# One decoder layer with 32 experts: the experts' weight slabs multiplied unsplit, in two column halves of TensorE, both products of one half ahead of both of the other

**Profile.** How to read it: one execution, slowest core, us unless ns; L and a number is a source line. 1 busy time by engine, 2 the same in 40 slices (tenths; PEclk the granted TensorE clock), 3 DMA queues, 4 the chain that set the end, 5 groups by cost and what they waited for, 6 DMA issues and landing times.

```text
span 1523.9 us, 17344 instructions
## 1 busy us (share of the span) xinstructions
PE 1470.5 (96%) x6721; PEld 1074.2 (70%) x6721; DVE 1201.9 (79%) x1246; ACT 1028.8 (68%) x1068; POOL 194.1 (13%) x102
## 2 busy tenths in 40 slices
PE   5999999999969999999999999999999999999997
PEld 4877799888756676667666767666767666666665
DVE  4767577777668888888888888888888888888886
ACT  4655566365446777777777777777777777777774
POOL 2000001221201111111112111112111112111111
PEclk9999999999979999999999999999999999999998
DMA  8443354343548999999999999999999999999994
GB/s 256 166 140 123 114 185 177 121 164 101 182 165 295 375 394 386 386 388 383 373 382 389 390 395 384 370 382 392 388 386 388 376 379 386 387 389 381 377 373 178
DMA packets 136521, 470.38 MB, mean 309 GB/s; under 512 B 7540, under 2 KB 7616, under 8 KB 136368
## 3 DMA queue, kind: packets, MB, share of 16 engines
q1 hardware_dynamic: 134736, 464.02, 81.8%
q0 software_dynamic: 1696, 5.17, 1.3%
HBM read 468.12 MB, written 1.05 MB: 308 GB/s over the span
## 4 chain that ended last, share of the span: by engine, by line
PE 79%; DMA 9%; DVE 7%; ACT 3%; issue 2%; POOL 1%; DVEq 0%; SPq 0%; ACTq 0%
PE pt L1015 27%; PE pt L1010 17%; PE pu L646 15%; DMA work<-in_w_gate_up 7%; PE pu L684 5%; PE pu L986 3%; PE pt L1028 2%; DVE w_lo L1906 2%; PE pb L956 2%; DMA work<-in_w_down 1%; PE pt L710 1%; PE pb L1049 1%; PE pa L1041 1%; DVE deep_lo L1906 1%; ACT w_hi L1388 1%
## 5 line engine op out<-in xcount | busy, mean ns | idle before, releaser
L1906 DVE TENSOR_TENSOR w_lo<-raw,w_hi 128x2048 fp32r<-128x2048 f32 x142 | 323.3, 2285 | 52.3 <-ACT w_hi L1388 52.2
L1388 ACT ACTIVATE w_hi<-raw 128x2048 fp32r<-128x2048 f32 x142 | 269.8, 1911 | 42.4 <-DMA raw<-in_w_gate_up 29.7
L1015 PE MATMUL pt<-w_hi,part_b 128*128 128x512 f32 x576 | 246.7, 428 | 0.0
L1010 PE MATMUL pt<-raw,part_b 128*128 128x512 f32 x512 | 240.4, 592 | 0.0
L1015 PE MATMUL pt<-w_lo,part_b 128*128 128x512 f32 x576 | 225.4, 391 | 0.0
L625 POOL TENSOR_TENSOR w_lo<-work,w_hi 128x2048 fp32r<-128x2048 f32 x24 | 109.7, 4571 | 705.7 <-ACT w_hi L1388 705.7
L646 PE MATMUL pu<-w_hi,part_a 128*128 128x512 f32 x512 | 169.7, 404 | 7.3 <-DVE w_lo L1504 5.4
L1504 DVE TENSOR_TENSOR w_lo<-raw,w_hi 128x2048 fp32r<-128x2048 f32 x56 | 128.7, 2317 | 49.0 <-ACT w_hi L1133 49.0
L1010 PEld LDWEIGHTS pt<-raw,part_b 128*128 128x128 f32 x512 | 96.8, 189 | 82.2 <-issue 76.7
L1911 DVE TENSOR_TENSOR summed<-pt,other_half 64x512 f32<-64x512 f32 x128 | 88.2, 689 | 65.7 <-ACT other_half L1398 64.4
L1015 PEld LDWEIGHTS pt<-w_lo,part_b 128*128 128x128 f32 x576 | 108.4, 188 | 31.5 <-issue 11.5
(11 more groups left out here) (304 smaller groups left out, 2658.1 us busy)
## 6 DMA issues: line engine op xcount, KB each, us to landing
raw<-in_w_gate_up SPq DMA_DIRECT2D x192, 1024.0 KB, 10.1
raw<-in_w_down SPq DMA_DIRECT2D x64, 1024.0 KB, 11.4
raw<-in_w_in SPq DMA_DIRECT2D x40, 1024.0 KB, 5.1
gate_s<-in_w_gate_up SPq DMA_DIRECT2D x32, 1024.0 KB, 10.1
work<-in_w_gate_up SPq DMA_DIRECT2D x32, 1024.0 KB, 11.5
gate_s<-in_w_down SPq DMA_DIRECT2D x32, 1024.0 KB, 11.3
work<-in_w_down SPq DMA_DIRECT2D x32, 1024.0 KB, 8.7
raw<-in_w_o_ssd SPq DMA_DIRECT2D x8, 1024.0 KB, 5.1
```

The lines of the kernel that those rows point to most:

```text
L1010: mm = pe.matmul(pt[:, b, :], operand[:, k, :].bitcast(F32), in_rows[slot_of(s)][:, kk, N * b:N * (b + 1)], start=opens, stop=last and kk ...
L1015: mm = pe.matmul(pt[:, b, :], operand[:, k, :], ring[q].rearrange("p a n -> p (a n)")[:, cols], start=opens and part == 0, stop=last and k ...
L1388: act.activation(ring_hi[ring_of(to, s)], slots[slot_of(s)], ACT.Copy).then_inc(hi_ready, 1)
L1906: dve.tensor_tensor(ring_lo[q], slots[slot_of(s)], ring_hi[q], ALU.subtract).then_inc(lo_ready, 1)
```

**Old kernel.**

- Time, median of 3: 1526.23 us
- The profiled execution's own time: 1525.65 us
- Its span: 1523.9 us
- PE (TensorE) busy: 1470.5 us, 96%
- DVE (VectorE) busy: 1201.9 us, 79%
- ACT (ScalarE) busy: 1028.8 us, 68%
- POOL (GpSimd) busy: 194.1 us, 13%
- HBM read: 468.12 MB
- Chain that ended last: PE 79%, DMA 9%, DVE 7%, ACT 3%, issue 2%
- First product of the first expert on the chain: 463.20 us
- TensorE's last slab products end on the chain: 1512.03 us
- Granted TensorE clock, mean: 0.989

**Reference program.**

```python
def expert_block(args):                      # 32 experts, 4 per token
    xblk, e = args
    gu = jnp.matmul(xblk, w_gate_up[e]) + b_gate_up[e]      # 1024 -> 2048
    g = jnp.minimum(gu[:, 0::2], SWIGLU_LIMIT)
    u = jnp.clip(gu[:, 1::2], -SWIGLU_LIMIT, SWIGLU_LIMIT)
    act = (u + 1.0) * (g * jax.nn.sigmoid(SWIGLU_ALPHA * g))
    return jnp.matmul(act, w_down[e]) + b_down[e]           # 1024 -> 1024
# out[token] += gate * expert_block(token)
```

**Change tried.** All 12 slabs are now float32 products of the raw slab. There are 12 slots, one for each slab of an expert, made of the space that the ring and the split buffers left; a slot is loaded again when the same slab's products of the expert before are done. Each product has a stationary operand of 64 columns, and the two halves of the slab's columns (b = 0, 1) go to output partitions 0 to 63 and 64 to 127 of one bank. The order within a slab is b outer, kk inner. The splits, the copies of the other half and the sums are gone, the gather sums both parts in one accumulation, and the combine works by 64-row halves.

```diff
-SLOTS = 6
-NATIVES = (0, 4, 8)
...
+        slots = [raw[:, RAW, :, :], raw[:, LAST[0], :, :], gate_s[:, :, :].rearrange("p t (k n) -> p (t k) n", n=N),
+                 raw[:, LAST[1], :, :], raw[:, LAST[2], :, :]]
+        slots += [freed[:, RING * part + q, :, :] for q in LAST for part in range(2)] + [w(H2, 2048, 4)]
...
+                for s in range(SLABS):
+                    if first:
+                        first_free(s)
                     else:
-                        sp.wait_ge(lo_ready, low_through(i, j, held))
+                        for b in range(2):
+                            sp.wait_ge(tile_done[b], done_through(i, j - 1, s))
+                    sp.dma_start(in_rows[s], expert_slab_source(e, s)).then_inc(slot_in[s], 16)
...
-                def slab(s, operand, first, done=None):
-
+                def slab(s, operand):
+
+                    bank = (j + s // 4) % 2
+                    pe.wait_ge(slot_in[s], loads_of(i, j, s))
                     for b in range(2):
...
                         for kk in range(2):
-                            k = 2 * ROW_BLOCKS[s % 4] + kk
...
-                            if is_native(s):
-                                mm = pe.matmul(pt[:, b, :], operand[:, k, :].bitcast(F32), in_rows[slot_of(s)][:, kk, N * b:N * (b + 1)],
-                                               start=opens, stop=last and kk == 1)
-                            else:
-                                q = ring_of(j, s)
-                                for part, ring in enumerate((ring_hi, ring_lo)):
-                                    mm = pe.matmul(pt[:, b, :], operand[:, k, :], ring[q].rearrange("p a n -> p (a n)")[:, cols],
-                                                   start=opens and part == 0, stop=last and kk == 1 and part == 1)
...
+                            k = 2 * (s % 4) + kk
+                            mm = pe.matmul(pt[ROWS * b:ROWS * (b + 1), bank, :], operand[:, k, :], in_rows[s][:, kk, N * b:N * (b + 1)],
+                                           start=s == 8 and kk == 0, stop=s % 4 == 3 and kk == 1, skip_group_check=True)
+                            if kk == 1:
+                                mm.then_inc(tile_done[b], 1)
...
             def combine(i, j):
...
-                    for hf in range(2):
-                        for part in range(2):
-                            mm = pe.matmul(pu[:, 2 * t + hf, :], p_rt[:, (j - 1) % 2, P * t:P * (t + 1)],
-                                           d_parts[:, part, N * hf:N * (hf + 1)], start=False, stop=True,
-                                           skip_group_check=True)
-                    mm.then_inc(combined, 1)
+                    for part in range(2):
+                        for b in range(2):
+                            rows = slice(ROWS * b, ROWS * (b + 1))
+                            mm = pe.matmul(pu[:, 2 * t + b, :], p_rt[rows, (j - 1) % 2, P * t:P * (t + 1)],
+                                           d_parts[rows, part, 0:N], start=False, stop=True, skip_group_check=True)
+                            if part == 1:
+                                mm.then_inc(combined[b], 1)
...
-                hi_part(j, 5)
-                hi_part(j, 6)
-                half(0, 0)
-                half(0, 1)
+                one_hot_turned()
+                sigmoid(0)
+                turned_act(0)
...
-                lo_part(j, 5)
-                summing(0, 0)
-                summing(0, 1)
+                clamps(0)
```

More of the change, by code:

```diff
@@ L82 @@
 MIXER_SLABS = FIRST_SLAB[-1] + 2
+LAST = [g % RAW for g in range(MIXER_SLABS - RAW, MIXER_SLABS)]
+RAW_SLOTS = {LAST[0]: 1, LAST[1]: 3, LAST[2]: 4}
 LAST_WOS = FIRST_SLAB[INDEX[("wos", 0)]] + 6
@@ L197, in sem, with at_end @@
             return ctx.enter_context(nc.semaphore(name))
+        def at_end():
+            return (nc.sbuf_base + 31) // 32 * 32
         raw = sb("raw", [P, RAW + 1, 4, N])
+        parts_at = at_end()
         w_hi = sb("w_hi", [P, RING, 4, N], F32R)
@@ L258, in decoder_layer @@
         pb = ctx.enter_context(nc.psum_tensor("pb", [P, N], F32))
-        slot_in = [sem(f"slot_in{i}") for i in range(SLOTS)]
-        raw_in = slot_in[:RAW]
+        slot_in = [sem(f"slot_in{i}") for i in range(SLABS)]
+        raw_in = [slot_in[RAW_SLOTS[q]] for q in range(RAW)]
         x_in = [sem(f"x_in{t}") for t in range(NT)]
@@ L276, in decoder_layer @@
         slab_used = sem("slab_used")
+        tile_done = [sem(f"tile_done{b}") for b in range(2)]
         consts = sem("consts")
@@ L373, in decoder_layer @@
         at_out = sem("at_out")
[L374 to L378, removed]
+        act_turned = sem("act_turned")
         d_hi = sem("d_hi")
         d_lo = sem("d_lo")
-        combined = sem("combined")
+        combined = [sem(f"combined{b}") for b in range(2)]
         final = sem("final")
@@ L422, in decoder_layer, with done_through @@
         narrow_t = dtb[0:64, 0:4, :].rearrange("p a b -> p (a b)")
-        slots = [raw[:, q, :, :] for q in range(RAW + 1)] + [gate_s[:, :, :].rearrange("p t (k n) -> p (t k) n", n=N), w(H2, 2048, 4)]
+        slots = [raw[:, RAW, :, :], raw[:, LAST[0], :, :], gate_s[:, :, :].rearrange("p t (k n) -> p (t k) n", n=N),
+                 raw[:, LAST[1], :, :], raw[:, LAST[2], :, :]]
+        slots += [freed[:, RING * part + q, :, :] for q in LAST for part in range(2)] + [w(H2, 2048, 4)]
         in_rows = [a.rearrange("p (k u) n -> p k (u n)", k=2) for a in slots]
         def loads_of(i, j, s):
[L430 to L449, removed]
+            before = sum(len(range(q, MIXER_SLABS, RAW)) for q in range(RAW) if RAW_SLOTS[q] == s)
+            return i * (16 * TURNED) + 16 * (before + j + 1)
+        def done_through(i, j, s):
+            return i * (TURNED * SLABS) + (j * SLABS + s + 1)
         slot = sb("slot", [P, NT, TABLE])
         gate = sb("gate", [P, NT, TABLE])
-        esel = sb("esel", [64, TABLE])
+        esel = sb("esel", [P, TABLE])
         count = sb("count", [P, EXPERTS])
@@ L478, in _, with first_free, expert @@
                     g += 1
[L480 to L487, removed]
-                    else:
-                        sp.wait_ge(lo_ready, low_through(i, j, held))
[L490 to L501, removed]
+            def first_free(s):
+                if s == 0:
+                    sp.wait_ge(turn_out, TURNS[("z", G - 1)] + 2)
+                elif s == 2:
+                    sp.wait_ge(mixed_ready, 2)
+                elif s in (1, 3, 4):
+                    sp.wait_ge(lo_ready, MIXER_SLABS - RAW + 1 + (1, 3, 4).index(s))
+                elif s < 11:
+                    sp.wait_ge(slab_used, MIXER_SLABS - RAW + 1 + (s - 5) // 2)
+                else:
+                    sp.wait_ge(turn_out, len(TURN_SPLIT))
+                    sp.wait_ge(h2_split, NT)
+            def expert(i, j, e, first=False):
+                for s in range(SLABS):
+                    if first:
+                        first_free(s)
+                    else:
+                        for b in range(2):
+                            sp.wait_ge(tile_done[b], done_through(i, j - 1, s))
+                    sp.dma_start(in_rows[s], expert_slab_source(e, s)).then_inc(slot_in[s], 16)
             for e in range(EXPERTS):
-                expert(*divmod(e, TURNED), e)
+                expert(*divmod(e, TURNED), e, e == 0)
             sp.wait_ge(tables, 2)
@@ L605, in _ @@
             pool.dma_start(br_row[:, :], b_router.partition_broadcast(P).rearrange("p a d -> p (a d)")).then_inc(route_in, 16)
-            pool.memset(b_gu[2 * EXPERTS:P, :].bitcast(F32), 0.0).then_inc(cleared, 1)
-            for i in range(2):
-                pool.dma_start(work[32 * i:32 * i + 32, BRAW:BRAW + 2048], b_gate_up[0]).then_inc(bias_in, 16)
+            halves = b_gate_up[0].rearrange("e (u b n) -> b e u n", u=2, b=2)
+            for i in range(4):
+                pool.dma_start(work[32 * i:32 * i + 32, BRAW:BRAW + D].rearrange("e (u n) -> e u n", u=2), halves[i // 2]).then_inc(bias_in, 16)
             for i in range(4):
@@ L614, in _ @@
             pool.wait_ge(turn_out, TURNS["mixed"] + 4)
-            pool.wait_ge(cleared, 1)
-            pool.memset(p_rt[:, 1, :].bitcast(F32), 0.0).then_inc(cleared, 1)
-            pool.wait_ge(cleared, 2)
             pool.memset(b_sel[:, :].bitcast(F32), 0.0).then_inc(cleared, 1)
[L620 to L637, removed]
         @block.tensor
@@ L955, in gather @@
                     for t in range(NT):
[L956 to L959, removed]
+                        mm = pe.matmul(dst, h2s[part][:, t, P * c:P * (c + 1)], p_tr[:, buf, t, :, :].rearrange("p e r -> p (e r)"),
+                                       start=part == 0 and t == 0, stop=part == 1 and t == NT - 1)
                 return mm
@@ L1021, in opening @@
-                def opening(u):
-                    def first(b):
-                        if u == 0:
```

(149 more changed lines are left out.)

187 lines of the change are left out of this document (48 added, 139 removed).

**Outcome.** Change in run time: -5.6%.

The changed kernel takes 1441.19 us (median of 4 runs, 1440.72 to 1442.42) against 1526.86 us of the kernel before on the same chip: a ratio of 0.9437, 95% interval 0.9421 to 0.9454. The forecast was 1435 us, with a range of 1405 to 1515. The profiled execution's span went from 1523.9 to 1439.0 us.

The account below looks back on a forecast made before the run. The prediction took the loads to bound the changed kernel at 30.9 us per expert: 31 x 30.9 us give 958 us, last slab near 1421, about 10 us after it, 1432 us; predicted 1435 us, range 1405 to 1515.

Parts of the forecast that it names:

- Overlap of the column halves: In the changed kernel's experts, products on different column halves overlap: 20.6 us of slabs per expert, against 41.3 one after another.
- forecast for that case: Without any overlap of column halves, 46 us per expert in the changed kernel, about 1940 us in all.
- a rival: Products hold back the other half's: 6 of 8 instruction times per slab, 35.5 us per expert, 1606 us; slower overall 0.17.
- TensorE's time: Per expert of the changed kernel: 20.6 us of slabs and about 4.5 us of small products, 25 us.
- The loads' rate: In the changed kernel's experts, loads set the pace at about 405 to 410 GB/s: 30.9 us per expert.
- the lower rate: Loads in the changed kernel's experts held at 386 GB/s: 1482 us; no chance of its own given.
- The head start: Twelve slots let the first expert load in the 77 GB/s stretch, all in SBUF when products start at about 461 us.
- The end: Last slab lands near 1421 us; about 10 us of last products, combine and store follow.
- a sum of 1432: Whole changed kernel: 31 x 30.9 us give 958 us, last slab near 1421, about 10 us behind it: 1432 us.
- TensorE paces the kernel before, with 2 us to spare: In the experts' part before the change, TensorE set the pace, about 2 us per expert before the loads would.

**Why the prediction came out right, and where steps of it were wrong.**

**The main cause.** Two limits of nearly the same length stood side by side in the kernel before: TensorE, busy 595 of 600 us (about 32.3 us per expert), and the loads, 12.58 MB per expert at an average of 385 GB/s (32.7 us). The change lowered both. TensorE's own pace fell to 26.4 us per expert, and the loads run at a steady 409 GB/s, 30.8 us per expert. The loads set the pace of the changed kernel: with half of each load alone it took 1317.94 us instead of 1441.19. The higher rate is some 61 us over 402.7 MB (1046 - 985). Another 15 us are the twelve slots' head start, since with six slots it took 1456.01 us. The other 9 us of the 84.9 are not assigned one by one. That TensorE's part had to fall too is read from its busy time and was not tried by itself. Why the loads' rate no longer dips is open; the last part of this section says what the runs exclude.

**Overlap of the column halves: right.** The forecast took it from a small case in the trace before, 8 instructions of 128 columns in 0.49 us. At 512 columns a slab takes 1.77 us. With both halves sent to one half of the array it took 3.43 us, and the kernel 1967.23 us. Without the overlap the change would have been a loss of 440 us (forecast for that case: about 1940 us). In the kernel before, an unsplit slab took 3.44 us at full width (twice 1.72) and a split one 1.84, so it is the overlap that makes unsplit slabs cheap enough. The forecast also named a rival: that a product holds back the other half's behind it, which would have made about 2.6 us of a slab and 1606 us in all; it didn't occur. The Trainium skill ("TensorE: Matmul & The Clock Gate", "The mechanism") has matmuls start and end strictly in program order, with no reordering. In that order two products of one half ahead of two of the other would take the rival's 2.6 us, so by the slab's 1.77 us this trace doesn't bear it out for column halves.

**The order: nearly nothing.** The two halves alternating took 1440.44 us at full loads. At TensorE's own pace, with half loads, it is worth 7.7 us (1310.24 against 1317.94), 0.24 us per expert.

**TensorE's time: sized well.** Forecast 25 us per expert (20.6 for the slabs, 4.5 beside them); measured 26.0 and 26.4 (21.2 and about 5). It has about 4.4 us to spare under the loads, so the miss costs nothing, except at the end.

**The loads' rate: the right number, and in part luck.** I took 405 to 410 GB/s from a stretch in which nothing dipped, and not the average of 386, by which the sum would have been 1482 us. The reason I gave was that slots came free in time in that stretch. The trace doesn't show this to be the difference: in the dip at 921 to 925 us two more loads were issued by 922.6 and stood behind the one being moved, and its packets themselves took longer. So nothing at hand said that the dips would go with this change; that they went was luck. The forecast named the lower rate as a rival, and its 1482 us lay inside the range. The Trainium skill ("DMA: Bandwidth & Descriptors", "Measured") gives 341 GB/s for 1 MB and 425 for 16 MB, for loads issued from GpSimd; 409 for a stream of 1 MB loads issued from SyncE lies between them.

**The head start: right in outcome, not in place.** I expected the first expert's further slabs to load in 440 to 460 us, where the kernel before moved 77 GB/s. That stretch still moved only 85. Eleven of the twelve loads were issued before 432 us and used the stretches ahead of it (352 GB/s instead of 263 in 420 to 440 us). All slabs were there when the products began at 460.32.

**The end: mis-sized.** I expected the last slab near 1421 us and 10 us behind it. It landed near 1426, since the last two loads ran below the full rate (193 GB/s in 1422 to 1424 us, 84 in the next two). The slab that TensorE waited for until 1421.25 was the third from last; 7.1 us of products followed to 1428.39, and then 10.6 us to the end at 1439.0. So 5 us later and 3 us longer than forecast explain 1439 against a sum of 1432.

**"TensorE paces the kernel before, with 2 us to spare": wrong.** The chain of waits was all TensorE for whole experts, and TensorE was 99% busy. Yet with four products fewer per expert (0.92 us) the kernel before took the same time (0.9994), with VectorE's low parts halved 0.9977 of it, with both of these together 0.9976. In each of those traces the chain led somewhere else and was just as long. What stayed was the loads' average of 382 to 383 GB/s. The loads had no 2 us to spare: at the rate that they really had they took as long as TensorE. The forecast didn't need this step, because after the change the loads bind either way; a forecast of a smaller change to the kernel before would have failed by it.

**What makes the dips: open.** They have a fixed place. Taken from the packets in the traces: of an expert's 12 loads in the kernel before, the sixth took 3.6 to 4.2 us from its first packet to its last in each of the experts 2 to 31, the fifth 2.6 to 3.3, and the last six of the twelve at most 2.75; at 409 GB/s a load takes 2.56. Of the sixth loads' packets, 32% took over 200 ns, where the median of all packets is 159. The sixth load alone is 1.4 of the 1.9 us per expert by which the loads were slower. In the changed kernel the fifth and sixth took 2.65 us at most, and with six slots 2.7. The runs exclude four reasons. It is not the number of slots (six slots in the changed kernel: 408 GB/s). It is not ScalarE and VectorE being busy (the changed kernel with work of nearly that size beside it: 409 GB/s, 1440.22 us). It is not the traffic of GpSimd's split, which ran from 929.75 to 934.30 us with the loads at 410 to 423 GB/s, while the dip was at 921 to 925. And with 4% of TensorE's time free the dips stayed (383 GB/s).

What also went with the change is the way in which slots are given back. Before, a slot was given back by a split that stood in the program order of ScalarE, VectorE or GpSimd, and the loads were issued unevenly; after, TensorE gives each back as it goes. The issue of loads, before and then after (SP timeline, start, length, loads issued in it):

```profile
902.95 10.82 SPq L498 DMA_DIRECT2D raw<-in_w_gate_up  x4
913.88 0.87 SPq L498 DMA_DIRECT2D gate_s<-in_w_gate_up  x1
916.41 0.37 SPq L498 DMA_DIRECT2D work<-in_w_gate_up  x1
920.00 2.56 SPq L498 DMA_DIRECT2D raw<-in_w_gate_up  x2
```

```profile
898.44 7.26 SPq L445 DMA_DIRECT2D freed<-in_w_gate_up  x3
905.79 8.21 SPq L445 DMA_DIRECT2D freed<-in_w_down  x3
```

That this makes the dips is not shown, and the queue speaks against the simplest form of it: the slow load is the one issued at 916.41, its packets ran from 921.4 to 925.0, and the two loads of the row at 920.00 stood behind it by 922.6, so the queue was not empty. TensorE's float32r products, the load order, the three-in-twelve mix of slabs, and splits that read the slots beside the loads also went with the change and were not tried one by one.

**What to carry to other kernels.**

When the chain of waits is all one engine and the loads' rate is close under its best, look at the rate in short slices and ask whether it dips below its best: a chain of waits names one path, and others of the same length may stand behind it. The best rate of an undisturbed stretch is what the loads can reach; whether a change reaches it is a guess as long as the cause of the dips is unknown, and the forecast should carry the average rate as a rival. Trading ScalarE and VectorE work for slower products on TensorE pays when the stationary operand is only 64 columns wide, because two products on different column halves share the array's time; check first that the trace holds a small case of it. Deepening the buffers here bought only the head start, not the rate.

**What the runs showed of the hardware.**

- Column halves overlap almost fully in either order: 8 instructions of 512 columns in 1.77 us against 3.43 on one half. Alternating halves gain 0.24 us per expert of 12 slabs at TensorE's own pace.
- A stream of 1 MB loads with rows of 4 KB ran at 409 GB/s, unchanged with ScalarE and VectorE at 64% and 74% busy. In the kernel before, the same loads fell to 300 GB/s and below for some microseconds (921.0 to 925.5 us) while the DMA engines' busy share stayed at 0.92 to 1.00: that share doesn't tell full rate from slow packets.
- TensorE at 90% busy, waiting for 0.6 us before a slab, kept a granted clock of 1.00, the upper of its two levels (2.4 GHz), through the experts' part.
